# Local attention taken two key-value heads at a time in one loop, with the value transposes in the query projection

**Trace summary.** One profiled execution on the slowest core, in us unless ns is written; L12 is line 12 of the kernel. 1 busy time (PEld: TensorE's weight loads), 2 busy tenths in 40 slices (PEclk: granted clock), 3 DMA queues, 4 the chain that ended last, 5 costly groups with the idle time before them and its releaser, 6 DMA issues.

```text
span 2689.5 us, 42307 instructions
## 1 busy us (share of the span) xinstructions
PE 2610.2 (97%) x16432; PEld 2424.4 (90%) x16432; DVE 1196.9 (45%) x2408; ACT 774.4 (29%) x1526; POOL 843.4 (31%) x476
## 2 busy tenths in 40 slices
PE   6999999999999999999999999999999999999997
PEld 6999999985667999999999999999954789999997
DVE  6434344663364544344364343435343344434344
ACT  4221222332264322222234222222243223221223
POOL 4332433451010333433334333233311034333432
PEclk9999999998999999999999999999955599999998
DMA  4222223244232132222214222221210212222211
GB/s 152 79 70 70 87 68 94 77 160 139 91 101 65 56 95 71 79 68 87 70 32 137 71 70 75 66 93 47 87 48 0 87 56 88 77 70 70 85 55 39
DMA packets 73069, 210.66 MB, mean 78 GB/s; under 512 B 8336, under 2 KB 22704, under 8 KB 72336
## 3 DMA queue, kind: packets, MB, share of 16 engines
q1 hardware_dynamic: 72976, 209.42, 24.4%
HBM read 191.09 MB, written 18.30 MB: 78 GB/s over the span
## 4 chain that ended last, share of the span: by engine, by line
PE 91%; DVE 4%; issue 2%; ACT 1%; POOL 1%; DMA 1%; SPq 0%; DVEq 0%; ACTq 0%; POOLq 0%
PE psa L330 17%; PE psa L331 17%; PE psa L332 17%; PE psb L330 9%; PE psb L331 9%; PE psb L332 9%; PE psb L1327 2%; PE psa L1302 2%; PE psa L1079 1%; PE psb L1098 1%; DVE split L411 1%; PE psb L952 1%; PE psb L1314 1%; PE psa L921 1%; PE psb L1086 1%
## 5 line engine op out<-in xcount | busy, mean ns | idle before, releaser
L330 PE MATMUL psa<-split,wa 128*128 128x320 f32 (+1 forms) x3120 | 967.3, 310 | 42.8 <-DVE split L411 20.4
L331 PE MATMUL psa<-split,wa 128*128 128x320 f32 (+1 forms) x3104 | 956.7, 308 | 0.0
L332 PE MATMUL psa<-split,wa 128*128 128x320 f32 (+1 forms) x3104 | 956.4, 308 | 0.0
L330 PEld LDWEIGHTS psa<-split,wa 128*128 128x128 f32 x3120 | 587.6, 188 | 48.3 <-DVE split L411 20.4
L317 POOL TENSOR_TENSOR wa<-raw,wa 128x1024 fp32r<-128x1024 f32 x211 | 503.3, 2406 | 378.6 <-ACT wa L309 378.6
L317 POOL TENSOR_TENSOR wb<-raw,wb 128x1024 fp32r<-128x1024 f32 (+1 forms) x99 | 235.0, 2374 | 1191.6 <-ACT wb L309 1191.6
L331 PEld LDWEIGHTS psa<-split,wa 128*128 128x128 f32 x3104 | 583.7, 188 | 1.3 <-issue 0.4
L332 PEld LDWEIGHTS psa<-split,wa 128*128 128x128 f32 x3104 | 583.8, 188 | 0.0
L608 DVE SCALAR_TENSOR_TENSOR xs<-psb,xs 128x320 f32<-128x320 f32 x736 | 349.6, 488 | 275.2 <-PE psb L332 275.2
L330 PE MATMUL psb<-acts,wb 128*128 128x320 f32 x1408 | 435.3, 309 | 1.1 <-DVE xs L608 0.9
L332 PE MATMUL psb<-acts,wb 128*128 128x320 f32 x1408 | 433.0, 308 | 0.0
(11 more groups left out here) (197 smaller groups left out, 2343.4 us busy)
## 6 DMA issues: line engine op xcount, KB each, us to landing
raw<-in_w SPq DMA_DIRECT2D x310, 512.0 KB, 3.9
park<-xs SPq DMA_DIRECT2D x2, 2560.0 KB, 9.0
xs<-park SPq DMA_DIRECT2D x2, 2560.0 KB, 9.1
work<-in_c_latT SPq DMA_DIRECT2D x8, 512.0 KB, 3.7
work<-in_c_lat SPq DMA_DIRECT2D x8, 512.0 KB, 3.6
xs<-in_x SPq DMA_DIRECT2D x2, 1280.0 KB, 8.6
y_out<-xs SPq DMA_DIRECT2D x8, 320.0 KB, 3.1
work<-q_park SPq DMA_DIRECT2D x16, 128.0 KB, 2.4
```

The lines of the kernel that those rows point to most:

```text
L330: nc.tensor.matmul(ps, w[0], xx[1], start=first, stop=False)
L331: nc.tensor.matmul(ps, w[1], xx[0], start=False, stop=False)
L332: return nc.tensor.matmul(ps, w[0], xx[0], start=False, stop=last)
```

**Starting point.**

- time, median of 3: 2684.28 us
- span of the profiled execution: 2689.5 us
- TensorE busy: 2610.2 us (97%)
- VectorE, ScalarE, GpSimd busy: 1196.9, 774.4, 843.4 us
- mean granted TensorE clock: 0.955
- share of TensorE in the chain that ended last: 91%

**Computes.**

```python
def sink_attention(q, k, v, bias, valid, sinks):
    ...
    s = jnp.einsum('bnqgrd,bnkgd->bngrqk', q, k).astype(jnp.float32) * (SWA_HEAD_DIM ** -0.5) + bias[None]
    s = jnp.where(valid[None, :, None, None], s, NEG_INF)
    sink = sinks.astype(jnp.float32).reshape(1, 1, SWA_KV_HEADS, SWA_REP, 1, 1)
    m = jnp.maximum(jnp.max(s, axis=-1, keepdims=True), sink)
    p = jnp.exp(s - m)
    p = p / (jnp.sum(p, axis=-1, keepdims=True) + jnp.exp(sink - m))
    return jnp.einsum('bngrqk,bnkgd->bnqgrd', p.astype(v.dtype), v)

def trunk(x, past_len, cache_lat, cache_rope, cache_k, cache_v, P):
    ...
        x = x + FFN_RES * swiglu(rms_norm(x, P['ffn_norm1'][layer]), ...)
        h = rms_norm(x, P['mix_norm'][layer])
        if layer < N_A_LAYERS:
            ...                                   # latent attention
        else:
            q = h @ P['swa_w_q'][bl]
            if cache_k is None:
                o = swa_prompt(q, kv_k, kv_v, P['rel_bias'], P['swa_sinks'][bl])
            else:
                ...
                o = swa_step(q, k_all, v_all, pos, kpos, P['rel_bias'], P['swa_sinks'][bl])
            y = o @ P['swa_w_o'][bl]
        x = x + y
        x = x + FFN_RES * swiglu(rms_norm(x, P['ffn_norm2'][layer]), ...)
```

**Change tried.** One loop of 24 steps takes the place of the two: 16 prompt steps and 8 sample steps, each for a pair of key-value heads (`e` is 0 or 1; their operands lie in partitions 0 to 63 and 64 to 127). All products and transposes of a step are issued together, those of the first head ahead of the second's. VectorE does each operation once for the pair, and normalises with a broadcast multiplication. Scores have two sets of two PSUM banks (`psa`), transposes one set of two (`psb` 0 and 1, before: one of two banks for each head), values two banks. In sample steps the queries of each sample are multiplied with that sample's keys alone. The value transposes, of the prompt and of the new tokens, are issued behind groups 7 and 11 of the query projection. The probabilities and their transposes move to memory shared with `acts`. Cached keys and cached values have semaphores of their own, and keys are asked for when the scores that read the buffer are done.

```diff
+    with nc.sbuf_tensor("plain", [P, 2 * 4 * T], F32) as plain:
+        pass
     acts = sb("acts", 2 * 4 * T, F32R)
...
-    w_pt = spare[:, 2048:3072].rearrange("p (s k n) -> p s k n", s=2, k=2)
+    w_p = plain[:, 0:12 * (BAND + 1)].rearrange("p (s r k) -> p s r k", s=3, r=4)
+    w_pt = plain[:, 2320:4368].rearrange("p (s k n) -> p s k n", s=2, k=2)
...
-    NW = (SEQ // CHUNK) * KVH
-    NSW = (NB // 2) * KVH
-
-
-    WO_TURNS = {6 + 2 * j: (U("swao", 0), j) for j in range(3)} | {18 + 2 * j: (U("swao", 1), j) for j in range(3)}
+    NW = (SEQ // CHUNK) * 2
+    NSW = (NB // 2) * 2
+    NPAIR = NW + NSW
+    WO_TURNS = {3 + j: (U("swao", 0), j) for j in range(3)} | {9 + j: (U("swao", 1), j) for j in range(3)}
...
+            if g == 7:
+                pe.wait_ge(n_std, 2 * (SUM_OF[N_SWA] + 1))
+                for j in range(4):
+                    for odd in range(2):
+                        first = P * j + CHUNK * odd
+                        n = min(P, SEQ - first)
+                        for g2 in range(2):
+                            last = nc.tensor.transpose(psb[0:n, j, (2 * odd + g2) * P:(2 * odd + g2 + 1) * P], kv[:, 2 + g2, first:first + n], ident[:, :])
+                    last.then_inc(v_tr, 1)
+            if g == 11:
+                pe.wait_ge(v_out, 8)
+                for bp in range(NB // 2):
+                    for b2 in range(2):
+                        new = slice(SEQ + (2 * bp + b2) * SQ, SEQ + (2 * bp + b2 + 1) * SQ)
+                        for g2 in range(2):
+                            last = nc.tensor.transpose(psb[0:SQ, bp, (2 * b2 + g2) * P:(2 * b2 + g2 + 1) * P], kv[:, 2 + g2, new], ident[:, :])
+                    last.then_inc(v_tr, 1)
+
...
+        def scores(p):
+
+            if p >= 2:
+                pe.wait_ge(b_s, p - 1)
+            banks = 2 * (p % 2)
+            if p < NW:
+                n, g2 = p // 2, p % 2
+                k0, kn = CHUNK * max(0, n - 2), w_keys(n)
+                for e in range(2):
+                    for rp in range(2):
+                        q = wq_p[lot(e, HD), g2, n, 2 * rp:2 * rp + 2, :].rearrange("p r q -> p (r q)")
+                        last = nc.tensor.matmul(psa[:, banks + e, 256 * rp:256 * rp + kn], q, kv[lot(e, HD), g2, k0:k0 + kn], start=True, stop=True)
+            else:
+                bp, g2 = (p - NW) // 2, p % 2
+                if g2 == 0:
+                    pe.wait_ge(wk_ins[bp % 2], 32 * (bp // 2 + 1))
+                    pe.wait_ge(wk_new, 2 * (bp + 1))
+                for e in range(2):
+                    for b2 in range(2):
+                        q = wq_s[lot(e, HD), g2, 2 * bp + b2, :, :].rearrange("p r q -> p (r q)")
+                        last = nc.tensor.matmul(psa[lot(b2, HD), banks + e, 0:SKEYS], q, w_kc[lot(e, HD), 2 * (bp % 2) + b2, g2, :], start=True, stop=True)
             last.then_inc(b_mm, 1)
...
+        def turn(p):
+            pe.wait_ge(b_nrm, 2 * p + 2)
+            if p:
+                pe.wait_ge(b_ptd, p)
             else:
-                pe.wait_ge(v_out, 2 * (t + 1))
-            for i, (c0, kn, _, _) in enumerate(w_parts(n)):
-                for rp in range(2):
-                    last = nc.tensor.transpose(psb[0:kn, t % 2, (2 * i + rp) * P:(2 * i + rp + 1) * P], w_p[:, t % 3, rp, 1 + c0:1 + c0 + kn], ident[:, :])
+                pe.wait_ge(b_vn, NB // 2)
...
+            if p < NW:
+                for i, (c0, kn, _, _) in enumerate(w_parts(p // 2)):
+                    for j in range(4):
+                        last = nc.tensor.transpose(psb[0:kn, i, lot(j, P)], w_p[:, p % 3, j, 1 + c0:1 + c0 + kn], ident[:, :])
+            else:
+                for e in range(2):
+                    nc.tensor.transpose(psb[0:SQ, 1, lot(e, P)], w_p[:, p % 3, e, 1 + WIN:1 + SKEYS], ident[:, :])
+                for e in range(2):
+                    last = nc.tensor.transpose(psb[:, 0, lot(e, P)], w_p[:, p % 3, e, 1:1 + WIN], ident[:, :])
             last.then_inc(b_tr, 1)
...
+        def values(p):
+            bank = 2 + p % 2
+            pe.wait_ge(b_ptd, p + 1)
+            if p >= 2:
+                pe.wait_ge(b_out, p - 1)
+            else:
                 pe.wait_ge(v_out, 8)
-            if e == 0 and t >= 4:
-                pe.wait_ge(b_out, t // 2 - 1)
-            parts = w_parts(n)
-            for i, (c0, kn, odd, tile) in enumerate(parts):
-                last = nc.tensor.matmul(psb[lot(e, HD), bank, 0:2 * P], w_v[0:kn, odd, tile, g * HD:(g + 1) * HD],
-                                        w_pt[0:kn, t % 2, i, :], start=i == 0, stop=i == len(parts) - 1)
+            if p < NW:
+                g2, parts = p % 2, w_parts(p // 2)
+                for e in range(2):
+                    for i, (c0, kn, odd, tile) in enumerate(parts):
+                        last = nc.tensor.matmul(psb[lot(e, HD), bank, 0:2 * P], w_v[0:kn, odd, tile, lot(2 * g2 + e, HD)],
+                                                w_pt[0:kn, p % 2, i, lot(e, 2 * P)], start=i == 0, stop=i == len(parts) - 1)
+            else:
+                bp, g2 = (p - NW) // 2, p % 2
+                if g2 == 0:
+                    pe.wait_ge(wv_ins[bp % 2], 32 * (bp // 2 + 1))
+                for b2 in range(2):
+                    for e in range(2):
+                        nc.tensor.matmul(psb[lot(e, HD), bank, lot(b2, HD)], w_vc[2 * (bp % 2) + b2][:, lot(2 * g2 + e, HD)],
+                                         w_pt[:, p % 2, 0, e * P + b2 * HD:e * P + (b2 + 1) * HD], start=True, stop=False)
+                    for e in range(2):
+                        last = nc.tensor.matmul(psb[lot(e, HD), bank, lot(b2, HD)], w_new(bp)[:, b2 * 256 + (2 * g2 + e) * HD:b2 * 256 + (2 * g2 + e + 1) * HD],
+                                                w_pt[0:SQ, p % 2, 1, e * P + b2 * HD:e * P + (b2 + 1) * HD], start=False, stop=True)
...
+        for p in range(3):
+            scores(p)
+        for p in range(NPAIR):
+            if p + 3 < NPAIR:
+                scores(p + 3)
+            turn(p)
+            if p:
+                values(p - 1)
+        values(NPAIR - 1)
...
+        for bp in range(NB // 2):
+            act.wait_ge(v_tr, 5 + bp)
+            nc.scalar.activation(w_new(bp), psb[0:SQ, bp, :], ACT.Copy).then_inc(b_vn, 1)
...
+        def exps(p):
+            act.wait_ge(b_stats, p + 1)
+            st = w_stat[:, p % 3, :]
+            for j in range(w_rows(p)):
+                nc.scalar.activation(w_p[:, p % 3, j, 0:1 + w_cols(p)], w_p[:, p % 3, j, 0:1 + w_cols(p)], ACT.Exp, bias=st[:, 4 + j:5 + j],
+                                     accum_out=st[:, 8 + j:9 + j]).then_inc(b_exp, 1)
+
+        def turned_in(p):
+
+            act.wait_ge(b_tr, p + 1)
+            if p >= 2:
+                act.wait_ge(b_pv, p - 1)
+            if p < NW:
+                for i, (_, kn, _, _) in enumerate(w_parts(p // 2)):
+                    done = nc.scalar.activation(w_pt[0:kn, p % 2, i, :], psb[0:kn, i, :], ACT.Copy)
+            else:
+                nc.scalar.activation(w_pt[0:SQ, p % 2, 1, 0:2 * P], psb[0:SQ, 1, 0:2 * P], ACT.Copy)
+                done = nc.scalar.activation(w_pt[:, p % 2, 0, 0:2 * P], psb[:, 0, 0:2 * P], ACT.Copy)
+            done.then_inc(b_ptd, 1)
+
+        def heads_hi(p):
+
+            act.wait_ge(b_pv, p + 1)
+            nc.scalar.activation(heads(sp_hi, p), head_sums(p), ACT.Copy).then_inc(b_hid, 1)
...
+        for p in range(NPAIR):
+            if p in WO_TURNS:
+                split_hi(act, *WO_TURNS[p])
+            if p + 1 < NPAIR:
+                exps(p + 1)
+            turned_in(p)
+            if p:
+                heads_hi(p - 1)
+        heads_hi(NPAIR - 1)
...
+        def biased(p):
+
+            g2, kn = p % 2, w_cols(p)
+            dve.wait_ge(b_mm, p + 1)
+            if p >= 3:
+                dve.wait_ge(b_tr, p - 2)
+            if p < NW:
+                src = psa_half[:, 4 * (p % 2):4 * (p % 2) + 4, 0:kn]
+                bias = w_bias[:, 4 * g2:4 * g2 + 4, BAND - kn:BAND]
+            else:
+                src = psa[:, 2 * (p % 2):2 * (p % 2) + 2, 0:kn]
+                bias = w_sbias[:, 2 * g2:2 * g2 + 2, :]
+            nc.vector.scalar_tensor_tensor(out=w_p[:, p % 3, 0:w_rows(p), 1:1 + kn], in0=src, scalar=W_SCALE,
+                                           in1=bias, op0=ALU.mult, op1=ALU.add).then_inc(b_s, 1)
...
+        def norm(p):
+            rows, kn = w_rows(p), w_cols(p)
+            dve.wait_ge(b_nrm, 2 * p + 1)
+            part = w_p[:, p % 3, 0:rows, 1:1 + kn]
+            factor = w_stat[:, p % 3, 12:12 + rows].rearrange("p (r o) -> p r o", o=1).to_broadcast([P, rows, kn])
+            nc.vector.tensor_tensor(part, part, factor, ALU.mult).then_inc(b_nrm, 1)
...
+        for p in range(NPAIR):
+
+            inverse(p)
+            if p + 2 < NPAIR:
+                biased(p + 2)
+            norm(p)
+            if p + 2 < NPAIR:
+                maximum(p + 2)
+            if p >= 2:
```

(263 more changed lines are left out.)

**Outcome.** Run time went down by 2.8%.

The changed kernel takes 2607.48 us (median of four, 2607.05 to 2613.14) where the kernel before took 2684.07 us (median of four, the three above and one more): 76.6 us less, a ratio of 0.9716 with a 95% interval of 0.9699 to 0.9733.

The account below looks back on a forecast made before the run. The prediction took TensorE at the 1.2 GHz level to bound local attention. Its terms were 38 us of savings minus 7 us of costs, 31 us, thus 2653 us, with a range of 2622 to 2669 us.

Parts of the forecast that it names:

- TensorE sets the time of the stage: In local attention TensorE works back to back, 4.71 us a full prompt head, while VectorE and ScalarE wait for it.
- The sum was made at half clock: Local attention at granted clock 0.50 (1.2 GHz): a pair costs nearly two heads, 9.4 us, except where products stand closer.
- a rival of one in eight: Local attention regains the 2.4 GHz level for part of its length, giving 2600 us or less; chance one in eight.
- Overlap of the scores, 0.6 us a pair: Scores on opposite partition halves following each other directly save 0.6 us in each of 24 pairs, 14 us.
- Transposes in longer runs, 0.2 us a pair: In local attention, four or eight transposes in one run save 0.2 us a pair, 4 us in all.
- The sample steps, some 0.6 us for scores a pair and 5 us in all for values: Sample pairs save 0.6 us each on scores; sample values, with operand heights alternating less often, give 5 us.
- The drain between the two loops, 3 us: The drain and refill between the prompt and sample loops cost 3 us, which one loop saves.
- the new tokens' value transposes, 4 us: Four groups of new-value transposes, about 1.0 us each at half clock, leave the loop: 4 us saved.
- The waits for cached keys and values, 8 us gone: In the sample part, two TensorE waits for reloaded cache values go, as keys and values are asked for apart: 8 us.
- Against it, 7 us: transposes in the query projection, a slower start: Costs: 32 transposes inside the query projection, about 4 us; four exponentials before the first turn and longer last steps, about 3.
- A longer chain per pair makes TensorE wait, 2 us a step: Rival: a pair's exponentials, copies, doubled VectorE steps and one transpose buffer stall TensorE 2 us a step, without overlap: 2700 us.

**Why the prediction was right in direction and wrong in size.**

The prediction was 2653 us, with 2622 to 2669 as its range; the kernel took 2607.48. **The main cause of the outcome is the order of the score products: products of two heads on opposite partition halves, issued directly behind each other, run at the same time, and where TensorE did not wait for VectorE at the lower clock, its granted clock then rose from 0.50 to 1.00.** With this one thing undone in the changed kernel it took 2648.46 us, 41.0 us more; with this one thing done in the kernel before, early enough for VectorE, it took 2637.48 us, 55.0 us less than the kernel before beside it (2692.48). Done one step later, so that TensorE stood 1.10 us in every second step, it left the clock at 0.50 and took 2687.66 us. Two of 14 executions of the kernel before took 2637.53 and 2632.95 us at the same mean clock without it, so the order makes the upper clock regular and is not the only way to it. Why the clock follows it was not tested.

- *TensorE sets the time of the stage.* Right. With its clock up, a full prompt pair fell from 9.42 to 4.18 us, and VectorE and ScalarE kept pace in most steps.
- *The sum was made at half clock.* This is the step that failed. It said that "a pair should cost nearly two heads, 9.4 us", and left the return of the 2.4 GHz level to a rival of one in eight, at 2600 us or less. The mechanism of that rival is what came, though the time stayed above its 2600 us. Before, the clock was at 0.50 from 1950 to 2139 us while TensorE was busy in 184.5 of the 189 us, so that being busy did not bring it back; the prompt scores used one partition half at a time. With the second head's scores set apart, at 9.22 us a pair and without a gap, it stayed at 0.50 too. The Trainium skill, "TensorE: Matmul & The Clock Gate", Part 1, says that sustained matmul activity releases the throttle. By the busy time of the trace (80.00 of 80 us at 0.50 in the kernel with the scores apart) this case does not agree, and the measurement decides. A fifth of that time went to transposes, but between them stood 7.3 us of scores and values without a gap.
- *Overlap of the scores, 0.6 us a pair.* Right mechanism, too small. At half clock eight passes (records of TensorE, two to a product) of two heads took 1.59 us, against 1.57 us for four, so 1.6 us a pair, not 0.6. The prediction had seen eight sample passes take 1.27 us against 1.25 for four and took about half of that. Of the 5.24 us that a full prompt pair lost, 0.2 came with the longer runs (9.42 to 9.22 us), about 1.5 is the overlap at half clock (an estimate: 1.6 of scores, 1.9 of transposes, 4.17 of values make 7.7 us) and about 3.5 is the clock (7.7 to 4.18 us). The Trainium skill, "TensorE: Matmul & The Clock Gate", Part 3 (packing small matmuls), says that products whose operands lie in different row groups run concurrently; the trace agrees (1.59 us for eight passes, 1.57 for four).
- *Transposes in longer runs, 0.2 us a pair.* Right: eight took 1.90 us at half clock, where twice four took 2.09.
- *The sample steps, some 0.6 us for scores a pair and 5 us in all for values.* Too small. At half clock the pair's eight score passes took 0.69 to 0.76 us (before 2.50), its sixteen value passes 1.65 us (before about 3.25). The prediction gave nothing to the narrower score products. They have 64 query columns, so that the four products of a pair differ in input half or output half. With the heads set apart, the four passes of one head, which differ in output half alone, took 0.68 us where the kernel before took 1.25, so that this half of the overlap is shown. From the end of the prompt values to the end of the stage 61.3 us became 24.9, 36.3 us less (some sample scores lie ahead of that border now).
- *The drain between the two loops, 3 us, and the new tokens' value transposes, 4 us.* Right in kind: before, TensorE stood 1.92 us up to 2081.92 us and the transposes took four times about 1.0 us; now it was busy in 17.93 of the 18 us in which the prompt pairs pass into sample pairs.
- *The waits for cached keys and values, 8 us gone.* Half right. One wait went. The other stayed, 4.24 us from 2031.95 us, because the queue asks for the last pair's keys behind the values of the pair before: that request waited for the value products until 2031.99 us, and the keys' left at 2032.85. The clock fell in this wait and stayed at 0.50 for the 17 us that were left of the stage.
- *Against it, 7 us: transposes in the query projection, a slower start.* About right: the transposes took two times 1.75 us in the projection, and the stage began 4.8 us later (the time of its start alone shows little: the same code reached it at 1936.0 us in another profiled execution, at 1943.8 in that of before). In the short first steps TensorE stood 3.1 us in all for the normalising.
- *A longer chain per pair makes TensorE wait, 2 us a step.* Not in most full steps, but where weights are split. GpSimd writes the next pair's sinks behind a split of 2.35 us, and VectorE stood idle 2.60 and 4.09 us up to its maximum over them. The normalising that followed took 1.91 and 2.64 us, where the ten others of its size took 0.95; both times it ended 0.8 us after GpSimd's next split (1965.92 and 1996.71 us). That the two engines hinder each other is the likely cause, not tested. TensorE, which waits for the normalising, stood 4.5 us up to 1966.8 us and 3.8 us up to 1997.6 us, the clock fell in both waits, and six and nine us at half clock followed. In all it stood 13.9 of the 66 us from 1948 us on, before 1.1 of 134.

**What to carry to other kernels.**

Where small float32 products bound a stage, look at the granted clock of the stretch before any duration is added up, and forecast the stage at both levels; the order of the products alone moved it here from 0.53 to 0.93 in the mean of the prompt loop. Products that use only half of the partitions should follow directly on products that use the other half, and their issue has to be early enough that the next engine, here VectorE, does not come to them late and keep TensorE waiting. A reordering of a few lines gave 55 us here, against 77 us for the rewritten loop.

**What was not expected of the hardware.**

- TensorE at 0.50 of its clock with 80.00 of 80 us busy: with scores of 64 rows, transposes and values one behind another, the clock did not rise for over 100 us; with two heads' scores at the same time it rose within about ten microseconds of each fall in the prompt part.
- Eight score passes on alternate halves cost what four on one half cost (1.59 and 1.57 us at half clock; the eight took 0.86 us at full clock), though the four of one half are issued first and only then the four of the other.
- One kernel, unchanged, has two times 54 us apart (12 times about 2689 us, twice about 2635 us), with mean clocks of 0.954 to 0.958 and of 0.979 and 0.980.
